# Projecting three head pairs of a differential attention in three rounded passes

## The edit

Pair 0 is projected as before. For pairs 1 to 3 the weights are loaded in six transfers instead of three, ScalarE rounds them into `wproj_hi` and VectorE writes the rest into `wproj_lo`, both half by half; x is split once per layer, into the free columns of `wproj_hi` and into `xg_lo`. TensorE makes each half of such a pair in three passes of eight fp32r matmuls: x high by w high, x low by w high, x high by w low.

```diff
--- before.py
+++ after.py
@@ -449,6 +449,8 @@
         ln_ev = sem("ln_ev")
         out_done = sem("out_done")
         df_mixed, df_turned, df_copied, df_values = (sem(f"diff_{x}") for x in ("mixed", "turned", "copied", "values"))
+        df_x_hi, df_x_lo, df_hi, df_lo = (sem(f"diff_{x}") for x in ("x_hi", "x_lo", "w_hi", "w_lo"))
+        df_in = [[sem(f"diff_in{odd}_{half}") for half in range(2)] for odd in range(2)]
         at_norm, half_turn, half_turned = sem("at_norm"), sem("half_turn"), sem("half_turned")
         vec_in, vec_turned, vec_ready = sem("vec_in"), sem("vec_turned"), sem("vec_ready")
         ident_ready, rest_in = sem("ident_ready"), sem("rest_in")
@@ -512,6 +514,14 @@
         parts_hi = Events(sem("parts_hi"), ("x", 2), ("o0", 1), ("o1", 1), ("o2", 2), ("y", 4))
         parts_lo = Events(sem("parts_lo"), ("o0", 1), ("x", 2), ("o1", 1), ("o2", 2), ("y", 4))
 
+        def diff_count(l, k, half):
+
+            return 2 * ((H_A - 1) * l + k - 1) + 1 + half
+
+        def diff_landed(l, k):
+
+            return 3 * DMA * (H_A // 2 * l + k // 2 + 1)
+
         def halves(x, m):
 
             return x.rearrange("p c s -> p (c s)").rearrange("p (g h j) -> p g h j", h=2, j=m)
@@ -769,6 +779,20 @@
                         sp.dma_start(dst[:, chunks, s], src[:, chunks, s, bass.ds(i.n(P), P)]
                                      ).then_inc(pair_in[w.odd][half], DMA)
 
+            def heads_diff(w_qkv):
+
+                for k in range(H_A):
+                    w = Step(n.load + k)
+                    room(w)
+                    dst = wproj[w.odd][:, 0:PAIR_COLS].rearrange("p (c s n) -> p c s n", c=KC, s=3)
+                    src = w_qkv.rearrange("(c p) (s n) -> p c s n", p=P, s=3)
+                    for half in range(2):
+                        chunks = slice(half * BC, (half + 1) * BC)
+                        for s in range(3):
+                            sp.dma_start(dst[:, chunks, s], src[:, chunks, s, k * P:(k + 1) * P]
+                                         ).then_inc(df_in[w.odd][half], DMA)
+                n.load += H_A
+
             def more_heads(w_qkv):
                 for k in range(1, N_PAIRS):
                     heads_in_halves(w_qkv, Step(k), Step(n.load + k))
@@ -876,7 +900,7 @@
             for l in range(DEPTH_2):
                 ffn(*gate_up_2(l, 0), A["ffn_w_down_2"][l, 0], False)
                 w = A["w_in_2"][l]
-                heads(w[:, 0:P_A], H_A)
+                heads_diff(w[:, 0:P_A])
                 linear(w, HGRN_BLOCKS[:1])
                 linear(w, [RWKV_BLOCKS[b] for b in RWKV_ORDER])
                 linear(w, HGRN_BLOCKS[2:3] + HGRN_BLOCKS[1:2] + HGRN_BLOCKS[3:])
@@ -942,9 +966,9 @@
                 if t == NT - 1 and half == 1:
                     n.x += 1
 
-            def project(w, t, lhsT, rhs, kc, dmas=2, mid=None, ps=None, entering=False):
-
-                if t == 0:
+            def project(w, t, lhsT, rhs, kc, dmas=2, mid=None, ps=None, entering=False, here=False):
+
+                if t == 0 and not here:
                     pe.wait_ge(w_in[w.odd], n.dmas(w, dmas))
                 for c in range(kc):
                     if entering and c % BC == 0:
@@ -1388,8 +1412,30 @@
                     i, w = pair_at(k), Step(loads + k)
                     if i.s >= 1:
                         pe.wait_ge(at_ev, i.n(2, -1 + t))
-                    project(w, t, xT, wproj[w.odd][:, 0:KC * 384].rearrange("p (c n) -> p c n", c=KC), KC,
-                            dmas=3, mid=mid, entering=k == 0)
+                    if k == 0:
+                        if t == 0:
+                            for half in range(2):
+                                pe.wait_ge(df_in[w.odd][half], diff_landed(l, k))
+                        project(w, t, xT, wproj[w.odd][:, 0:PAIR_COLS].rearrange("p (c n) -> p c n", c=KC), KC,
+                                mid=mid, entering=True, here=True)
+                        return
+                    toks = slice(t * P, (t + 1) * P)
+                    hi, lo = (b[w.odd][:, 0:PAIR_COLS].rearrange("p (c n) -> p c n", c=KC) for b in (wproj_hi, wproj_lo))
+                    for of_x, of_w in (("hi", "hi"), ("lo", "hi"), ("hi", "lo")):
+                        for c in range(KC):
+                            if t == 0 and c % BC == 0:
+                                half = c // BC
+                                if of_w == "lo":
+                                    pe.wait_ge(df_lo, diff_count(l, k, half))
+                                elif of_x == "hi":
+                                    pe.wait_ge(df_hi, diff_count(l, k, half))
+                                if k == 1 and of_w == "hi":
+                                    pe.wait_ge(df_x_hi if of_x == "hi" else df_x_lo, 2 * l + 1 + half)
+                            x = pair_x_hi(c)[:, toks] if of_x == "hi" else xg_lo[:, c, toks]
+                            last = nc.tensor.matmul(proj_ps[t][:, 0:384], rounded(x), rounded((hi if of_w == "hi" else lo)[:, c, :]),
+                                                    start=(of_x, of_w) == ("hi", "hi") and c == 0,
+                                                    stop=of_w == "lo" and c == KC - 1, skip_group_check=True)
+                    last.then_inc(proj_done, 1)
 
                 def turn_pair(k):
 
@@ -1436,7 +1482,7 @@
 
                     w = Step(loads + pairs)
                     if half == 0:
-                        pe.wait_ge(w_in[w.odd], DMA * (n.landed[w.odd] + 3 * pairs // 2 + 2))
+                        pe.wait_ge(w_in[w.odd], DMA * (n.landed[w.odd] + 2))
                     pe.wait_ge(at_ev, pair_at(pairs - 1).n(2, 1 + half))
                     slot = wproj[w.odd][:, :].rearrange("p (c n) -> p c n", c=KC)
                     for q in range(2 * half, 2 * half + 2):
@@ -1467,7 +1513,7 @@
                 weigh(1)
                 turn_pair(3)
                 hgrn_queries(1)
-                n.loaded(pairs, 3)
+                n.loaded(pairs, 0)
                 n.loaded(1, 2)
                 n.lin += 1
                 turn_mixed(2)
@@ -2188,10 +2234,26 @@
                     act.wait_ge(proj_done, 2 * (loads + pairs) + 1 + half)
                     nc.scalar.copy(q_raw[:, half * 512:(half + 1) * 512], proj_ps[half][:, :]).then_inc(ln_ev, 1)
 
-                for k in range(2):
-                    evac(k, 0)
-                    evac(k, 1)
+                def round_diff(k):
+
+                    w = Step(loads + k)
+                    for half in range(2):
+                        act.wait_ge(df_in[w.odd][half], diff_landed(l, k))
+                        cols = pair_half(half)
+                        nc.scalar.copy(rounded(wproj_hi[w.odd][:, cols]), wproj[w.odd][:, cols]).then_inc(df_hi, 1)
+
+                round_diff(1)
+                for half in range(2):
+                    act.wait_ge(x_split, 4 * (3 * DEPTH + 1 + 3 * l) + 3 + half)
+                    chunks = slice(half * BC, (half + 1) * BC)
+                    nc.scalar.copy(rounded(pair_x_hi_parts[half][:, :, :]), xT[:, chunks, :]).then_inc(df_x_hi, 1)
+                evac(0, 0)
+                evac(0, 1)
+                round_diff(2)
+                evac(1, 0)
+                evac(1, 1)
                 copy_qk(0)
+                round_diff(3)
                 evac(2, 0)
                 weights(0)
                 evac(2, 1)
@@ -2926,14 +2988,32 @@
                                     heads_rs[:, 0:2].unsqueeze(2).broadcast_to([P, NT, P]),
                                     ALU.mult).then_inc(at_o, 1)
 
-                v.drain()
+                def rest_of_diff(k, halves=range(2)):
+
+                    w = Step(n.load + k)
+                    for half in halves:
+                        cols = pair_half(half)
+                        v.wait_ge(df_hi, diff_count(layer, k, half))
+                        V.tensor_tensor(rounded(wproj_lo[w.odd][:, cols]), wproj[w.odd][:, cols], wproj_hi[w.odd][:, cols],
+                                        ALU.subtract).then_inc(df_lo, 1)
+
+                v.drain()
+                for half in range(2):
+                    chunks = slice(half * BC, (half + 1) * BC)
+                    v.wait_ge(df_x_hi, 2 * layer + 1 + half)
+                    V.tensor_tensor(rounded(xg_lo[:, chunks, :]), xT[:, chunks, :], pair_x_hi_parts[half][:, :, :],
+                                    ALU.subtract).then_inc(df_x_lo, 1)
+                rest_of_diff(1)
                 squares(0)
                 turn_heads(0)
+                rest_of_diff(2)
                 v.drain()
                 squares(1)
                 turn_heads(1)
                 logits(0)
+                rest_of_diff(3, [0])
                 mix(0)
+                rest_of_diff(3, [1])
                 squares(2)
                 turn_heads(2)
                 logits(1)
```

## The computation

```python
H_A = 4
DH_A = 64
W_A = H_A * 2 * DH_A          # 512
p = u @ w_in                  # u: 256 x 1024
pa = p[..., :P_A]             # P_A = 3 * W_A
qa = pa[..., :W_A].reshape(B, S, H_A, 2, DH_A)
ka = pa[..., W_A:2 * W_A].reshape(B, S, H_A, 2, DH_A)
va = pa[..., 2 * W_A:].reshape(B, S, H_A, 2 * DH_A)
...
q = rope(rms_norm_2(q, qk_norm_w[0]), positions)
k = rope(rms_norm_2(k, qk_norm_w[1]), positions)
s = jnp.einsum('bqhmd,bkhmd->bhmqk', qb, kb) * scale
p = jax.nn.softmax(jnp.where(causal, s, -jnp.inf), axis=-1)
p = p[:, :, 0] - lam * p[:, :, 1]
outs.append(jnp.einsum('bhqk,bkhe->bqhe', p, vb))
...
o = rms_norm_2(o, subln_w) * (1.0 - lam_init)
```

## Where the time went without the edit

| | before |
|---|---|
| median of 3 runs | 3719.78 us (3717.36 to 3720.93) |
| the profiled execution | 3721.98 us, its span 3720.3 us |
| TensorE matmul (PE) busy | 3630.2 us, 98% |
| TensorE weight load (PEld) busy | 2949.0 us, 79% |
| VectorE (DVE) busy | 2239.5 us, 60% |
| ScalarE (ACT) busy | 1578.5 us, 42% |
| GpSimd (POOL) busy | 1094.1 us, 29% |
| mean granted clock of TensorE | 0.994 |
| 3100 to 3120 us (attend_diff, layer 1) | PE 20.00, DVE 11.77, ACT 5.96 us busy, DMA share 0.54, 136 GB/s |
| 3120 to 3140 us | PE 20.00, DVE 15.09, ACT 4.54 us busy, DMA share 0.50, 164 GB/s |
| 3140 to 3160 us | PE 17.71, DVE 11.86, ACT 5.87 us busy, DMA share 0.30, 104 GB/s |

### One profiled run, no edit

The page is one execution under the profiler, slowest core; times in us unless marked ns, Lnnn a source line. Parts: engine busy times, 40 slices in busy tenths (PEclk is TensorE's granted clock), DMA queues, the critical chain, the costliest instruction groups (busy, mean ns, idle before and its releaser), DMA issues.

```text
span 3720.3 us, 46981 instructions
## 1 busy us (share of the span) xinstructions
PE 3630.2 (98%) x17799; PEld 2949.0 (79%) x17799; DVE 2239.5 (60%) x2505; ACT 1578.5 (42%) x2083; POOL 1094.1 (29%) x574
## 2 busy tenths in 40 slices
PE   8999999999999999999999999999999999999999
PEld 6787888877888778888788786787788786797787
DVE  5666767566666457675676545447654545448654
ACT  4365444454443353435543432334443432235443
POOL 6800848405747018482066001031000001031000
PEclk9999999999999999999999999999999999999999
DMA  7745767546766257675476454312465553302563
GB/s 265 241 133 177 253 214 249 176 146 227 252 211 231 83 194 258 199 258 162 128 267 208 154 170 114 136 35 91 157 214 177 175 165 115 136 13 91 179 205 125
DMA packets 494414, 649.75 MB, mean 175 GB/s; under 512 B 17227, under 2 KB 394594, under 8 KB 494242
## 3 DMA queue, kind: packets, MB, share of 16 engines
q1 hardware_dynamic: 473508, 569.62, 47.1%
q0 software_dynamic: 19584, 75.50, 5.8%
q10 hardware_dynamic: 1150, 2.29, 0.2%
HBM read 646.29 MB, written 1.05 MB: 174 GB/s over the span
## 4 chain that ended last, share of the span: by engine, by line
issue 57%; POOLq 20%; PE 15%; POOL 7%; ACT 0%; DMA 0%; SPq 0%; DVE 0%; ACTq 0%; DVEq 0%
POOLq L632 8%; POOLq L634 6%; POOLq L636 6%; PE bank L1516 4%; PE bank L984 3%; POOL mod_zone L639 2%; POOL modrow L639 2%; PE bank L954 1%; PE bank L1685 1%; PE bank L1696 1%; POOL modrow L621 1%; POOL mod_zone L621 1%; PE bank L961 1%; PE bank L963 1%; PE bank L962 1%
## 5 line engine op out<-in xcount | busy, mean ns | idle before, releaser
L2540 DVE TENSOR_TENSOR wproj_lo<-wproj,wproj_hi 128x2048 fp32r<-128x2048 f32 x252 | 758.4, 3014 | 130.6 <-ACT wproj_hi L1935 130.6
L984 PE MATMUL bank<-wproj_hi,x_hi 128*128 128x512 f32 x2112 | 532.6, 394 | 7.6 <-DVE arena L2661 4.0
L984 PE MATMUL bank<-wproj_lo,x_hi 128*128 128x512 f32 x2112 | 538.6, 397 | 0.6 <-ACT x_hi L1926 0.6
L984 PE MATMUL bank<-wproj_hi,x_lo 128*128 128x512 f32 x2112 | 522.9, 390 | 0.6 <-DVE x_lo L2601 0.6
L1984 ACT CAST actT_hi<-bank 128x512 fp32r<-128x512 f32 x132 | 77.5, 587 | 1050.6 <-PE bank L1012 1050.6
L984 PEld LDWEIGHTS bank<-wproj_hi,x_hi 128*128 128x128 f32 x2112 | 397.1, 189 | 98.8 <-issue 7.6
L1935 ACT CAST wproj_hi<-wproj 128x2048 fp32r<-128x2048 f32 x252 | 470.6, 1914 | 6.9 <-DMA wproj<-in_ffn_w_gate_up 6.6
L596 POOL TENSOR_SCALAR rstd<-sumsq 128x1 f32<-128x1 f32 x38 | 7.6, 200 | 1548.2 <-ACT tok L1907 1548.2
L984 PEld LDWEIGHTS bank<-wproj_hi,x_lo 128*128 128x128 f32 x2112 | 396.2, 188 | 83.1 <-DVE x_lo L2601 1.0
L984 PEld LDWEIGHTS bank<-wproj_lo,x_hi 128*128 128x128 f32 x2112 | 388.2, 189 | 79.4 <-ACT x_hi L1926 3.3
L2671 DVE TENSOR_TENSOR actT_lo<-bank,actT_hi 128x512 fp32r<-128x512 f32 x132 | 91.2, 691 | 571.9 <-ACT actT_hi L1984 571.9
(11 more groups left out here) (443 smaller groups left out, 5438.9 us busy)
## 6 DMA issues: line engine op xcount, KB each, us to landing
wproj<-in_ffn_w_gate_up SPq DMA_DIRECT2D x336, 512.0 KB, 6.1
wdown<-in_ffn_w_down SPq DMA_DIRECT2D x132, 1024.0 KB, 5.0
wproj<-in_ffn_w_gate SPq DMA_DIRECT2D x84, 512.0 KB, 5.0
wproj<-in_ffn_w_up SPq DMA_DIRECT2D x84, 512.0 KB, 6.5
wproj<-in_w_in SPq DMA_DIRECT2D x40, 1024.0 KB, 7.3
mod_zone<-in_mod_w POOLq DMA_DIRECT2D x36, 1024.0 KB, 6.1
modrow<-in_mod_w POOLq DMA_DIRECT2D x36, 1024.0 KB, 5.9
wproj<-in_sb_w_qkv SPq DMA_DIRECT2D x96, 256.0 KB, 4.4
```

What stands on the lines that cost most here:

```text
L984: last = nc.tensor.matmul(proj_ps[t][:, :], rounded(x_part[of_x](c)[:, toks]), rounded(w_part[of_w][:, c, :]), start=start and c == 0, sto ...
L2540: V.tensor_tensor(rounded(wproj_lo[w.odd][:, cols]), src[:, cols], wproj_hi[w.odd][:, cols], ALU.subtract).then_inc(cols_lo, 1)
```

## Measured

Run time stayed within half a per cent, up by 0.21%.

The changed kernel takes 3727.61 us as the median of 15 runs (3724.8 to 3730.06), the kernel before 3719.92 us (15 runs). The ratio is 1.0021, with a 95% interval of 1.0013 to 1.0029: slower by 7.7 us, which lies just over the forecast's 0.2% bound, and the interval holds values on both sides of it. The profiled executions took 3727.05 us (span 3725.3 us) and 3721.98 us (span 3720.3 us).

What follows compares the result with a forecast made beforehand. VectorE's order, delaying the first head's output that TensorE awaits, was taken to bound it: TensorE's 6 us per layer are spent, 2 to 3 us more per layer, about 5 us in all, giving 3725 us, between 3713 and 3736.

Steps and rivals of the forecast that it cites:

- 0.2% bound: Whole kernel: a time within 0.2% counts as no change; chances 0.52 for within it, 0.14 faster, 0.34 slower.
- TensorE's saving: Projections of pairs 1 to 3: TensorE does 1.0 us less per half, 6.0 us per layer, 12 us over both layers.
- the 6 us of a layer: TensorE's projections: the 6 us less work per layer is spent on waits by the last projection.
- the first heads rotated about 1 us later: Head turn of pair 0: it ends about 1 us later, and TensorE, now early, waits for it.
- a stop of some 3 us: Pair 3's second half: its low part comes behind logits and mix and stops TensorE some 3 us.
- delayed copy of pair 1: After the wait for pair 0's head turn, TensorE waits for pair 1's delayed copy; no size given.
- The term that was too small: First head's output, for which TensorE waits: about 2 us later by VectorE's order, nothing behind it giving that back.
- The other side: VectorE's added work falls into its waits, first head's output no later, much of 12 us stays: about 3711 us; faster 0.14.
- the added work: VectorE, per layer: six weight subtractions of 1.75 us and two of x, about 1.2 us each, 12.8 us.

## Looking back

### Why the prediction of a small loss was right, and where it was off

**The forecast and the time.** The forecast was 3725 us, about 5 us over the kernel before, within 3713 to 3736 us, with 0.52 for no change within 0.2% and 0.34 for slower. Measured were 3727.61 against 3719.92 us, +7.7 us or 0.21%, on the border between the two. So wide a range would have held a kernel without any loss as well, so what bears out the mechanism is the order of events below, not the time.

**What set the end.** The main cause of the 7.7 us is VectorE's order of work. The six subtractions per layer that make the low parts of the weights, 1.75 us each, stand between the head norms, the logits and the mixes. They put off the output of the first head, for which TensorE already waited 2.3 us before the change, by 3.2 to 3.3 us in each of two layers (45.8 us before, 49.0 to 49.1 us after, measured from the copy of pair 0's second half). With all the change's work on the other engines but the old fp32 projections, the kernel took 7.1 us more than before (ratio 1.0019, 1.0010 to 1.0028) and the output came 3.3 us late again. With the subtractions of the weights taken out of the changed kernel, it took 2.6 us more than before in place of 7.7 us; with them taken out of the kernel with the fp32 projections, 2.3 us in place of 7.1 us. So by the medians they cost 5.1 and 4.8 us, and by the profiles of the stage, summed over both layers, 6.0 us (206.98 against 201.02) and 7.2 us (207.00 against 199.83), where the kernel before took 200.59 us. With pair 3 left as it was before the change, and so without its two subtractions, the output was 1.0 us late. Whether TensorE projects in rounded passes or in fp32 moves the medians by 0.6 us at most.

**TensorE's saving was sized nearly right.** The forecast gave it 1.0 us per half, 12 us in all, from passes that start 1.39 us apart. That holds for the second and third pass of a half; the first takes 1.5 us behind other work. A half went from 5.16 to 4.26 us, so the saving is about 0.9 us per half, nearer 11 than 12 us (an estimate from the halves that can be told apart). The Trainium skill, page "FP8 and Floating Point Precision", section "TensorE Precision Notes", says that true fp32 takes four passes through the array; the rows give 5.16 / 1.39 = 3.7 passes' worth, which roughly agrees.

**Why nothing of it was left.** The forecast said that by the last projection the 6 us of a layer would be spent. They were, and more: the next work behind it, the queries of the following block, started 37.00 us after the copy of pair 0 (3135.70 - 3098.70) where it was 35.61 us before (3132.51 - 3096.90). TensorE waited 0.67 us and 0.58 us for rotated heads and 0.96 + 2.56 us for pair 3's low part. The forecast had the first heads rotated about 1 us later (0.96 us was measured) and a stop of some 3 us for the low part of pair 3's second half (2.56 us); the other two stops it did not name. Nor did it count the clock behind the last one: the granted clock was 0.50 from 3127.80 to 3129.80 us and 0.72 over the next 2 us, where the same work had 1.00 before. The wait that it expected for the delayed copy of pair 1 did not show in the changed kernel: the copy started at 3107.36 us, while TensorE still waited for the heads. In the kernel without subtractions it did show, with 0.97 to 0.99 us, since there the heads were ready sooner and the copy stood behind a cast that had waited for its weights.

**The term that was too small.** The forecast put the output of the first head about 2 us later per layer and the sum at 5 us; it came 3.3 us later, and the stage grew by 6.4 us. The path was right and this size was off. Followed from the copy of pair 0's second half, VectorE was 0.9 us late at the first norms, 1.5 us at the second, 1.1 us at the first logits, 1.7 us at the first mix and 3.3 us at the third norms. Its waits before the change took in the rest: 4.82 us before the first norms, 2.88 us before the second, 1.05 us before the first mix. But the last subtraction, pair 3's second half, stands between this mix and the third norms, where VectorE had no wait, and there its whole 1.7 us went into the delay. Before:

```profile
3119.31 0.18 DVE L2902 RECIPROCAL rinv<-rowsum 128x4 f32<-128x4 f32 x1 [1.05 <-ACT arena L2175]
...
3120.51 0.75 DVE L2912 SCALAR_TENSOR_TENSOR arena<-arena,rinv 128x128 f32<-128x128 f32 x2
3121.17 0.68 DVE L2867 TENSOR_TENSOR arena<-arena 128x512 f32<-128x512 f32 x1
```

After:

```profile
3123.97 0.75 DVE L2974 SCALAR_TENSOR_TENSOR arena<-arena,rinv 128x128 f32<-128x128 f32 x2
3124.63 1.75 DVE L2997 TENSOR_TENSOR wproj_lo<-wproj,wproj_hi 128x1536 fp32r<-128x1536 f32 x1
3126.30 0.69 DVE L2929 TENSOR_TENSOR arena<-arena 128x512 f32<-128x512 f32 x1
```

From there nothing took any of it back. The forecast gives no working for its 2 us (nor for making 2 to 3 us per layer of them), so it is not known where it lost the other 1.3 us. One wait behind the third norms looks as if it could have taken them in, VectorE's 1.47 us for the copy of pair 3's second half. It did not. ScalarE makes this copy after the exponentials of pair 1, which wait for VectorE's own logits. The timelines of ScalarE show it. Before:

```profile
3129.99 0.40 ACT L2175 ACTIVATE arena<-arena,negmax 128x128 f32<-128x128 f32 x1 [2.34 <-DVE negmax L2897]
...
3132.27 0.48 ACT L2161 COPY arena<-bank 128x384 f32<-128x384 f32 x1
```

After:

```profile
3135.12 0.40 ACT L2221 ACTIVATE arena<-arena,negmax 128x128 f32<-128x128 f32 x1 [3.31 <-DVE negmax L2959]
...
3137.37 0.45 ACT L2207 COPY arena<-bank 128x384 f32<-128x384 f32 x1
```

The copy follows the exponentials' start by 2.28 us before and 2.25 us after: it moved with VectorE, whose wait for it stayed at 1.41 us. A wait gives slack only if what ends it does not depend on the engine that is late.

**The other side.** The strongest way to a gain was that the added work falls into VectorE's waits and most of the 12 us stays. Most of the added work did fall into waits: of 12.9 us per layer (six subtractions of 1.75 us and two of 1.22 us; the forecast had 12.8 us) 3.3 us came through. But the 12 us were not to be had: even without the six subtractions, the chain through VectorE got only 1.2 us shorter per layer, TensorE stood for 5.5 us, and the kernel ended at 1.0004 of the time before (0.9995 to 1.0013). Shorter projections only move up what waits for a projection, and here that is the copies of pair 1: VectorE's norms behind them came 0.75 us sooner.

**What stays open.** By the medians 2.3 to 2.6 us of the 7.7 us are there without the subtractions of the weights, that is with the six transfers, ScalarE's casts and the two subtractions of x. Neither interval tells this from nothing (0.9998 to 1.0016, and 0.9995 to 1.0013), and no run takes the transfers or the casts out by themselves. The kernel with the rounded passes and without those subtractions should have ended 2.4 us under the one before by its two outputs, and it ended 2.6 us over by the medians. Part of this is TensorE's clock in its profile: in layer 1 the second half of x was projected at granted clocks of 0.83, 0.50 and 0.81 in three stretches of 2 us, where the kernel with all the change's other work but fp32 projections had 1.00 throughout, and the way to pair 0's copy took 18.10 us in place of 16.48 us:

```profile
3089.02:3091.02 2.00, 2.00 (x11) 0.83 0.26 98
3091.02:3093.02 2.00, 2.00 (x5) 0.50 0.00 0
3093.02:3095.02 2.00, 2.00 (x6) 0.81 0.03 8
```

Behind its waits of 5.5 us the rest of the stage took 38.4 and 38.8 us in place of 37.9 us. The Trainium skill, page "TensorE: Matmul & The Clock Gate", section "What's actually happening", says that the window behind the clock is free-running and is not reset when a kernel starts, so that the moment at which the clock rises depends on where in it the first matmul falls. No run here shows the window itself; that two waits of 2.29 us in the middle of a program gave a clock of 1.00 and of 0.63 fits it. These are single executions; how much of the medians the clock makes was not measured.

### What to carry to other kernels

Ask of every wait that is to hide new work what ends it; if that goes back to the engine that gets the work, the wait moves along and hides nothing. An engine that is 98% busy need not be on the path: when it already waits for another engine's output in the stage, cutting its work there brings little (at most 1.2 us of about 5.4 us per layer here), and work given to that other engine costs whatever finds no true wait of its own (3.3 us of 12.9 us here). Before trading work from TensorE to VectorE, measure the distance between the last thing VectorE waits for and the output that TensorE waits for.

### What was not expected of the hardware

After a stop of the same length TensorE's granted clock was 1.00 in one execution and 0.63 over the next 4 us in another; after stops of 5.5 us it was 0.50 over the next 4 us in one kernel, while the kernel with the change's other work but fp32 projections, after a wait of 5.52 us, had 0.50 in the first 2 us and 0.76 in the next 2 us. With 1.00 the rest of the stage took 36.4 us, with 0.57 to 0.63 over the first 4 us 37.8 to 38.1 us, and with 0.50 38.4 to 38.8 us. In one place a spell of low clock fell on other work from kernel to kernel. In the changed kernel without the subtractions of the weights (stretches of 4 us, at the last products of layer 0's mixer) it came here:

```profile
2664.71:2668.71 4.00, 2.56 (x12) 1.00 1.10 351
2668.71:2672.71 4.00, 3.57 (x10) 0.73 0.52 163
2672.71:2676.71 4.00, 4.00 (x16) 0.85 0.00 0
```

In the kernel before it came one or two stretches earlier, where TensorE stood still for part of the time:

```profile
2662.46:2666.46 4.00, 2.75 (x17) 0.82 1.04 395
2666.46:2670.46 4.00, 3.88 (x14) 0.76 1.10 352
2670.46:2674.46 4.00, 3.54 (x14) 1.00 0.53 165
```

From the end of the stage to the next transposes of x behind this place it took 335.55 us before and 337.11 us in the kernel without these subtractions, although no instruction between them was changed: 1.6 us, half of the 3.3 us by which the subtractions delay a layer's output. The 16 matmuls in the last two stretches of the first table took 5.25 us from start to start and 3.65 us in the kernel before.
